# Loading paged attention values by row numbers: one indirect DMA per tile in place of two page copies

## The diff under test

The first stage works out a table of row numbers, `vrow_of`: column n holds, for partition p, 64 times the page number of tile n's page p % 2, plus p // 2. For this the page table is broadcast to all partitions by one DMA, turned to float, and put together in four VectorE operations with a new constant `place`. In the forgetting attention each tile of values on GpSimd's queue is then one indirect DMA of 128 rows of 4 KB by the column of the table; the semaphore counts follow (one DMA adds 16, two added 32). Tiles loaded from SyncE's queue keep the two page copies, as do all keys.

```diff
         "small": np.stack([np.full(P, v) for v in (1e-6, 1.0, 64e-5, 1e-12)], 1),
+        "place": np.stack([i % 2, i // 2], 1).astype(np.float32),
...
+    vrow_of = sb(top, "vrow_of", [P, NSEQ * PAGES // 2], I32)
...
                     for dst, src in small:
                         pool.dma_start(dst, src).then_inc(small_in, 16)
+                    pool.dma_start(pt_all[:, :], I["page_table"].rearrange("b p -> (b p)").unsqueeze(0).to_broadcast([P, NSEQ * PAGES])).then_inc(pa_in, 16)
                     pool.wait_ge(small_in, 16 * len(small))
...
                     copy_group(4)
+                    dve.wait_ge(pa_in, 16)
+                    nc.vector.tensor_copy(pt_f[:, :], pt_all[:, :]).then_inc(pf_ok, 1)
+                    dve.wait_ge(pf_ok, 1)
+                    nc.vector.tensor_tensor(pt_odd[:, :], pt_f[:, 1::2], pt_f[:, 0::2], ALU.subtract).then_inc(pf_ok, 1)
+                    dve.wait_ge(pf_ok, 2)
+                    nc.vector.scalar_tensor_tensor(pt_odd[:, :], pt_odd[:, :], C["place"][:, 0:1], pt_f[:, 0::2], ALU.mult, ALU.add).then_inc(pf_ok, 1)
+                    dve.wait_ge(pf_ok, 3)
+                    nc.vector.tensor_scalar(vrow_of[:, :], pt_odd[:, :], float(PAGE // 2), C["place"][:, 1:2], ALU.mult, ALU.add).then_inc(pf_ok, 1)
                     copy_group(5)
                     cond["finish"](dve, 0)
+                    dve.wait_ge(pf_ok, 4)
...
-                    return V[t % VR], v_in[t % VR], LANDED * (t // VR + 2)
-                return V[t % VR], v_in[t % VR], LANDED * (t // VR + 1)
+                    return V[t % VR], v_in[t % VR], V_LANDED * (t // VR + 2)
+                return V[t % VR], v_in[t % VR], V_LANDED * (t // VR + 1)
...
-            load_k, load_v = load_page("cache_fox_k"), load_page("cache_fox_v")
+            load_k, load_v_pages = load_page("cache_fox_k"), load_page("cache_fox_v")
+            v_rows = I["cache_fox_v"][0].rearrange("n (p e) h d -> (n p) (e h d)", e=2)
+
+            def load_v(eng, n, dst, done):
+
+                if eng is nc.sync:
+                    load_v_pages(eng, n, dst, done)
+                else:
+                    nc.gpsimd.indirect_dma_start(dst[:, :], None, v_rows, bass.IndirectOffsetOnAxis(ap=vrow_of[:, n:n + 1], axis=0),
+                                                 bounds_check=320 * PAGE // 2 - 1, oob_is_err=False).then_inc(done, 16)
```

More of the change, by code:

```diff
@@ L384, in as_rows @@
                 return a.rearrange(f"{' '.join(names)} -> ({' '.join(names)})").rearrange("(c p) -> c p", p=P)
+            pt_all = sb(sc, "pt_all", [P, NSEQ * PAGES], I32)
+            pt_f = sb(sc, "pt_f", [P, NSEQ * PAGES])
+            pt_odd = sb(sc, "pt_odd", [P, NSEQ * PAGES // 2])
+            pa_in, pf_ok = sem("pa_in"), sem("pf_ok")
             pgc = sb(sc, "pgc", [P, 6 * P])
@@ L1162, in _, with attend_past @@
                         nc.gpsimd.tensor_scalar(DG[h][:, qt, :], ident, rinv[:, U % SR, h:h + 1], None, ALU.mult).then_inc(dg_ok, 1)
-    def attend_past(nt, E, TU, KR, VR, LEAD, chunk0, Q, KNEW, VNEW, load_k, load_v, bias_of, new_bias_of, K_home, k_in, V_home=(), v_first=(), LANDED=16):
+    def attend_past(nt, E, TU, KR, VR, LEAD, chunk0, Q, KNEW, VNEW, load_k, load_v, bias_of, new_bias_of, K_home, k_in, V_home=(), v_first=(), LANDED=16, V_LANDED=16):
         QB, QH, QL = Q
```

## The computation

```python
def _gather_pages(pool, page_table):
    g = pool[page_table]
    return g.reshape((g.shape[0], g.shape[1] * g.shape[2]) + pool.shape[2:])

# cache_fox_k, cache_fox_v: (1, 320, 128, 8, 64); page_table: (8, 32) int32
past = (_gather_pages(cache_fox_k[i], page_table),
        _gather_pages(cache_fox_v[i], page_table),
        _gather_pages(cache_fox_logf[i], page_table))

# in the forgetting attention, per sequence:
k_all = jnp.concatenate([pk, k], axis=1); v_all = jnp.concatenate([pv, v], axis=1)
cum = jnp.cumsum(lf_all, axis=1)
s = q @ k_all * ATTN_SCALE + cum_q - cum_k        # causal
y = softmax(s) @ v_all
```

## The kernel as it stood

| | |
|---|---|
| timed executions, median of 3 | 2687.7 us (2677.56 to 2688.43) |
| profiled execution, span | 2672.3 us |
| busy: TensorE / VectorE / ScalarE / GpSimd | 85% / 54% / 33% / 13% |
| mean granted TensorE clock | 0.901 |
| HBM read / written | 377.98 MB / 10.70 MB |
| values of the forgetting layer, GpSimd's queue | 244 DMAs of 256 KB |

### Profiler output for the unedited kernel

The page is one execution under the profiler, slowest core; times in us unless marked ns, Lnnn a source line. Parts: engine busy times, 40 slices in busy tenths (PEclk is TensorE's granted clock), DMA queues, the critical chain, the costliest instruction groups (busy, mean ns, idle before and its releaser), DMA issues. The chain is left out here.

```text
span 2672.3 us, 64653 instructions
## 1 busy us (share of the span) xinstructions
PE 2283.5 (85%) x26373; PEld 1774.1 (66%) x26373; DVE 1439.1 (54%) x2313; ACT 873.1 (33%) x1577; POOL 346.0 (13%) x555
## 2 busy tenths in 40 slices
PE   6898888787977997779999979998777777999998
PEld 3566777766744884657777757664666655777776
DVE  2446777675573447575433365557666656544233
ACT  2335443442231222333322231146333323333222
POOL 1003233332000000101100000014111110111000
PEclk8889888888986996889999989999788888999999
DMA  7323899997356000213333324451999931332331
GB/s 247 103 85 129 291 349 324 347 340 265 88 186 217 4 3 5 78 54 89 87 86 89 88 67 138 134 174 41 266 298 276 280 111 41 87 86 84 91 88 60
DMA packets 308578, 392.58 MB, mean 147 GB/s; under 512 B 25616, under 2 KB 226650, under 8 KB 308308
## 3 DMA queue, kind: packets, MB, share of 16 engines
q1 hardware_dynamic: 276580, 282.15, 34.6%
q0 software_dynamic: 31728, 106.59, 12.4%
HBM read 377.98 MB, written 10.70 MB: 145 GB/s over the span
## 5 line engine op out<-in xcount | busy, mean ns | idle before, releaser
L820 PE MATMUL bank<-yT,WH 128*128 128x288 f16 x3200 | 534.4, 291 | 46.1 <-DVE yT L674 34.6
L820 PEld LDWEIGHTS bank<-yT,WH 128*128 128x128 f16 x3200 | 315.1, 99 | 145.5 <-issue 48.3
L884 DVE SCALAR_TENSOR_TENSOR WL<-wring,WH 128x1024 f16<-128x1024 f32 x194 | 255.3, 1320 | 259.9 <-ACT WH L864 259.8
L1370 DVE TENSOR_TENSOR KL<-bank,KH 128x512 f16<-128x512 f32 x416 | 283.3, 688 | 192.1 <-ACT KH L1346 184.2
L1346 ACT CAST KH<-bank 128x512 f16<-128x512 f32 x416 | 242.6, 586 | 380.4 <-PE bank L1264 380.1
L820 PE MATMUL bank<-uT,WH 128*128 128x288 f16 x2048 | 338.0, 288 | 10.7 <-DVE WL L884 10.7
L820 PE MATMUL bank<-yT,WL 128*128 128x288 f16 x1600 | 332.3, 290 | 0.0
L864 ACT ACTIVATE WH<-wring 128x1024 f16<-128x1024 f32 x194 | 203.5, 1054 | 267.0 <-PE bank L820 220.9
L820 PEld LDWEIGHTS bank<-uT,WH 128*128 128x128 f16 x2048 | 201.5, 98 | 63.3 <-DVE WL L884 11.3
L820 PE MATMUL bank<-uT,WL 128*128 128x288 f16 x1024 | 210.9, 288 | 0.0
L820 PE MATMUL bank<-hT,WH 128*128 128x288 f16 x960 | 162.3, 293 | 32.1 <-DVE hT L711 21.4
(11 more groups left out here) (452 smaller groups left out, 3946.5 us busy)
## 6 DMA issues: line engine op xcount, KB each, us to landing
wring<-in_ada_w SPq DMA_DIRECT2D x96, 512.0 KB, 4.7
vslot<-in_cache_fox_v POOLq DMA_DIRECT2D x182, 256.0 KB, 5.4
vTd<-in_state_dil_k SPq DMA_DIRECT2D x80, 512.0 KB, 12.3
vslot<-in_state_dil_v POOLq DMA_DIRECT2D x78, 512.0 KB, 12.7
yT<-in_cache_fox_k SPq DMA_DIRECT2D x128, 256.0 KB, 5.5
krows<-in_cache_fox_k SPq DMA_DIRECT2D x128, 256.0 KB, 5.2
wring<-in_mlp_up SPq DMA_DIRECT2D x64, 512.0 KB, 4.0
wring<-in_mlp_down SPq DMA_DIRECT2D x64, 512.0 KB, 3.9
```

What stands on the lines that cost most here:

```text
L820: last = nc.tensor.matmul(bank[b + h][:, 0:HALF], w[s % 2][:, c, :], x[:, s % parts * KC + c, h * HALF:(h + 1) * HALF], start=(s % parts = ...
L884: nc.vector.scalar_tensor_tensor(WL[s % 2][:, :, :], w[:, :, :], WSCALE, WH[s % 2][:, :, :], ALU.mult, ALU.subtract).then_inc(w_free, 1)
L1370: nc.vector.tensor_tensor(KL[i][:, :], turned[n % NT][:, :], KH[i][:, :], ALU.subtract).then_inc(lo_out, 1)
```

## On the chip

The edit saved 0.52% of the run time.

The changed kernel takes 2673.87 us (median of 9, 2658.69 to 2681.48), the kernel before in the same session 2688.33 us (median of 9, 2677.56 to 2691.67). The ratio is 0.9948, 95% interval 0.9925 to 0.9971: 14 us faster, between 8 and 20.

The account below looks back on a forecast made before the run. The prediction took a full DMA side to limit the gain, no engine alone setting the stage's pace; 2687.7 us less 8 of VectorE's wait plus 1 for first-stage operations gave about 2680 us, range 2657 to 2703.

Parts of the forecast that it names:

- issue time on GpSimd: Forgetting layer's cached attention: of about 2.3 us issue a value tile, 1.1 to 1.2 us goes, over 122 tiles.
- VectorE's wait for the maximum: Forgetting layer's cached attention: VectorE waited 9.0 us for GpSimd's maximum over partitions; about 8 us expected back.
- faster by over 0.5%: Whole kernel: outcome given chance 0.35, beside 0.42 for within 0.5% and 0.23 for slower.
- A limit by the DMA side: Forgetting layer's cached attention: DMA engines busy 0.95 of a stretch at 346 GB/s limit what can be won.
- bursts of values: Forgetting layer's cached attention: two value tiles issued in half the time, where key loads already made TensorE wait 16.0 us.
- TensorE would hardly see the values: Forgetting layer's cached attention: TensorE hardly sees the saved issue time, having waited 2.1 us in all for values.
- The table's cost: First stage: four small VectorE operations lose perhaps a microsecond, mostly falling into idle time.

## Review

### Why the prediction was right, and by how much it fell short

**The main cause.** The kernel became 14 us faster (2688.33 to 2673.87 us, ratio 0.9948, interval 0.9925 to 0.9971) mainly because the maximum over partitions, one operation for each of 8 sequences in GpSimd's queue, no longer starts late. Before, it stood behind page copies issued every 1.15 us, 0.54 of it the copy and 0.6 idle time that went with a page number in a register. It started 1.41 us after its input was ready (its lateness, a mean over the seven sequences after the first), and VectorE, whose next work needs it, stood idle meanwhile. After the change it starts 0.33 us after. With the maximum alone delayed by two register reads, all value loads left as changed, the gain was lost (1.0031, interval 1.0013 to 1.0049; about 1.000 without the 7.8 us that this edit cost once, in the first sequence). With register reads put ahead of the change's loads the gain was lost too (1.0011, 0.9992 to 1.0031), and moving the maximum ahead of two of these slow loads brought back 0.9971 (0.9947 to 0.9995). In the kernel before, the same move alone took the lateness to 0.10 us but the time only to 0.9984 (0.9964 to 1.0005). So a late maximum is shown to cost the gain; that its being early makes up all of the 14 us isn't shown.

**The change's own operation isn't the cause.** Forecast was that what counts is issue time on GpSimd, not the form of the transfer. This held: the old page copies with page numbers fixed when the program is built took 0.9964 (0.9940 to 0.9987) of the time before, with no indirect DMA at all. What costs the time is that the page number comes through a register: 0.60 to 0.62 us of idle between two page copies, none with fixed numbers (1.07 us for two). How this divides between reading the register and taking the copy's address from it isn't shown. The Trainium skill gives `tensor_load` a floor of about 600 ns ("DMA: Bandwidth & Descriptors", Latency and other measured facts). The trace doesn't bear this out for these reads: the TENSOR_LOAD records of GpSimd in the kernel before, from 250 to 650 us, last 0.28 to 0.31 us each.

**The size was too small.** The prediction took 9.0 us of VectorE's wait for the maximum, gave 8 of it back and took 1 off for the table, a net gain of 7; the wait fell from 9.0 to 2.2 us, 6.8 us, but the time fell by 14 (8 to 20). The mis-sized term, as far as is known, is the price of a microsecond of lateness, which the sum put at the wait alone. In the three profiled runs with a late maximum (1.12 to 1.41 us) it took 49.4 to 50.0 us from one maximum to the next, mean 49.6; in the four with an early one (0.10 to 0.33 us) 47.6 to 48.5 us, mean 47.9. So 1.07 us less lateness (mean 1.25 against 0.19) went with 1.7 us less for a sequence, 12 us over seven. The wait goes on to TensorE: in the kernel before, where VectorE stood for 3.50 us, the next key split began at 491.71 us although ScalarE's half of it had been there since 485.97, and from 250 to 680 us TensorE waited 39.5, 40.4 and 46.3 us for key splits in the runs with a late maximum, 29.2 to 36.7 us in those with an early one. The stretch from the first maximum to the last, before and then after (us, busy us of TensorE, its weight loads, VectorE, ScalarE and GpSimd, then clock, DMA share, GB/s):

```profile
289.50:635.54 346.04, 279.38 (x5504) 244.39 (x5504) 253.54 (x409) 144.94 (x248) 124.15 (x231) 0.88 0.94 341
```
```profile
296.47:631.26 334.79, 273.27 (x5500) 235.76 (x5500) 253.20 (x409) 144.71 (x248) 117.43 (x120) 0.91 0.95 350
```

Of the 11.25 us that went, 6.1 are busy time of TensorE for the same matmuls, at a mean granted clock of 0.91 instead of 0.88; VectorE's busy time is unchanged. That is this pair. With the maximum alone made late, TensorE was busy for 276.7 us in that stretch, no longer than in the runs with an early one (273.3 to 280.8), and the clock doesn't separate the runs cleanly either (0.86 to 0.89 with the late maximum, 0.89 to 0.91 without). How much of the price is the clock's stays open.

How far the forecast fell short is less sure than the 12 us suggest. In this pair the whole stage, from VectorE's first key split to its last division of an output, was only 6.6 us shorter (402.6 to 396.0): 3.5 of the 11.25 us were lost ahead of the first maximum and 1.1 behind the last. And the net gain forecast lies just below the measured 8 to 20. Of the chances, "faster by over 0.5%" had 0.35; at 0.52%, with an interval from 0.29% to 0.75%, it is chance that the time fell on that side of the line.

**A limit by the DMA side wasn't there.** The prediction feared that DMA engines busy for 0.95 of the stage would limit the gain, or that bursts of values would hold up the keys. From the first maximum to the last the rate rose with the pace, from 341 to 350 GB/s at a share of 0.94 and 0.95, and TensorE's waits for keys stayed at 31 us in both (16.0 and 15.3 us on the two groups of key buffers before, 12.4 and 18.8 after). A DMA share of 0.95 was no proof of a bound. That TensorE would hardly see the values was right, though the 2.1 us taken for its whole wait leave out 1.6 us for tiles in other buffers: 3.7 us before, 3.3 after.

**The table's cost.** The prediction gave the four VectorE operations of the first stage about 1 us. In the trace they lie in a wait for TensorE that was there already; VectorE's rows of the kernel before and then of the one after:

```profile
68.01 0.41 DVE L326 COPY modrow<-bank 128x256 f32<-128x256 f32 x1
76.65 0.43 DVE L326 COPY modrow<-bank 128x256 f32<-128x256 f32 x1 [8.22 <-PEq L318]
```
```profile
71.36 0.41 DVE L328 COPY modrow<-bank 128x256 f32<-128x256 f32 x1
71.70 0.28 DVE L576 CAST pt_f<-pt_all 128x256 f32<-128x256 int32 x1
72.02 0.29 DVE L578 TENSOR_TENSOR pt_odd<-pt_f 128x128 f32<-128x128 f32 x1
72.34 0.35 DVE L580 SCALAR_TENSOR_TENSOR pt_odd<-pt_odd,cst,pt_f 128x128 f32<-128x128 f32 x1
72.73 0.29 DVE L582 TENSOR_SCALAR vrow_of<-pt_odd,cst 128x128 int32<-128x128 f32 x1
80.07 0.42 DVE L328 COPY modrow<-bank 128x256 f32<-128x256 f32 x1 [7.05 <-PEq L320]
```

The stage is 3.4 us behind in this run, but already ahead of these operations. Whether the one extra DMA plays a part isn't settled: the first key turn of the attention stage came at 250.6, 250.1, 250.5 and 245.2 us in the runs with the table, and at 247.2, 245.8 and 247.3 us in those without.

**What stays open.** Two kernels kept the slow issue and only moved the maximum: they gained 4 and 8 us (0.9984 and 0.9971). The two with quick issue, the change and the page copies with fixed numbers, gained 14 and 10 us (0.9948 and 0.9964). The intervals overlap, so a share of the issue time itself is neither shown nor ruled out. Part of the difference can be the move's own cost: with it TensorE waited 4.5 and 4.7 us in the last sequence for values whose loads now stood behind the maximum. Over the whole stage the profiled executions don't tell the two apart: with the move alone it was 7.3 us shorter than before, with the change 6.6.

### What to carry to other kernels

Look at what stands behind DMA issues in an engine's queue: an off-path engine that is busy for 13% of the span still held up two others, because one short operation came after a run of loads. Moving that operation ahead of the loads, or taking page numbers in registers out of the issue loop, can be worth more than the wait itself shows, since the engine that stands holds up the next: the change took 6.8 us off the wait and 14 us off the time. It can also be worth less: with the maximum alone moved, 8.3 us of wait went and the time fell by 4 us, within its noise. A time that a profile calls "issue" may be a semaphore wait with a register read behind it: 170.7 us of "issue" became 16.5 us, and 155.1 us of wait for a buffer, when the reads went.

### What the runs showed of the hardware

An indirect DMA of 128 rows took GpSimd 0.99 us (the median), but about 1.44 us right behind the maximum over partitions; a plain one of 64 rows took 0.54 us, and the plain one of 128 rows that loads the other layer's values also 0.54 us. The Trainium skill says of descriptor generation that many descriptors can be emitted before the cost shows ("DMA: Bandwidth & Descriptors", Anatomy of one DMA): the two plain DMAs agree, with 0.54 us for 64 rows and for 128. The indirect one took 0.45 us more; whether for its descriptors isn't shown.

Two register reads ahead of each indirect DMA added only 0.35 us to loads in a row (0.65 us of idle instead of 0.30), two ahead of the maximum made it 1.1 us later (1.23 us instead of 0.10), and a page copy with its number from a register went with 0.6 us of idle. With the two reads ahead of it, the stage's first maximum on GpSimd started 6.3 us after two MODIFY_POOL_CONFIG instructions; where these ran early, while GpSimd waited, nothing of it was seen.
